# Which blocks of block 2's down projection use seven products: (7, 10, 12, 16, 18) becomes (7, 10, 12, 14, 16, 19)

## What was changed

In pair 0 of the second down projection the set of treated blocks gains block 14, and block 19 takes the place of block 18. Pair 1 and the first down projection keep their sets. Blocks 12 and 16 keep buffers of their own for the activation sums; the others of this projection take two buffers in turn, so 14 takes the buffer of 7, and 19 that of 10.

```diff
-D_SEVEN = (((3, 6, 8, 12, 14, 18), (3, 6, 8, 10, 12, 14, 16, 18)), ((7, 10, 12, 16, 18), (4, 7, 10, 12, 14, 16, 18)))
+D_SEVEN = (((3, 6, 8, 12, 14, 18), (3, 6, 8, 10, 12, 14, 16, 18)), ((7, 10, 12, 14, 16, 19), (4, 7, 10, 12, 14, 16, 18)))
 KEPT = (12, 16)
```

## What the kernel has to compute

```python
def conv_ffn(h, w_up, conv_w, conv_b, w_down):
    s = h.shape[1]
    u = h @ w_up
    ...
    gate, up = jnp.split(u, 2, axis=-1)
    return (jax.nn.silu(gate) * up) @ w_down
```

## The kernel as it stood

| what | value |
|---|---|
| time, median of 3 runs | 2393.08 us (2391.85 to 2393.77) |
| the profiled execution's own time | 2393.54 us |
| its span in the profile | 2391.7 us |
| PE busy | 2383.0 us (100%), 13209 matmuls |
| DVE (VectorE) busy | 1808.9 us (76%) |
| ACT (ScalarE) busy | 1352.2 us (57%) |
| chain of waits that ended last | PE 98%, ACT 1% |
| granted TensorE clock | 9 of 10 or more in all 40 slices |

### Profiler output for the unedited kernel

How to read it: one execution, slowest core, us unless ns; L and a number is a source line. 1 busy time by engine, 2 the same in 40 slices (tenths; PEclk the granted TensorE clock), 3 DMA queues, 4 the chain that set the end, 5 groups by cost and what they waited for, 6 DMA issues and landing times.

```text
span 2391.7 us, 36385 instructions
## 1 busy us (share of the span) xinstructions
PE 2383.0 (100%) x13209; PEld 2014.4 (84%) x13209; DVE 1808.9 (76%) x2308; ACT 1352.2 (57%) x1746; POOL 48.1 (2%) x107
## 2 busy tenths in 40 slices
PE   9999999999999999999999999999999999999999
PEld 8888888888888888888888888898888888888887
DVE  6578865888888889897568575577777677798975
ACT  5467744555555556556655455465555555565565
POOL 2300000000000000000000000000000000000000
PEclk9999999999999999999999999999999999999999
DMA  8654545566666655656665555656665665566664
GB/s 265 194 145 116 150 161 183 184 203 192 204 191 205 196 192 199 209 194 202 177 192 163 167 150 186 192 185 185 201 185 177 203 190 180 193 200 206 221 213 150
DMA packets 235266, 448.58 MB, mean 188 GB/s; under 512 B 14400, under 2 KB 31636, under 8 KB 234768
## 3 DMA queue, kind: packets, MB, share of 16 engines
q1 hardware_dynamic: 231712, 434.83, 58.1%
q0 software_dynamic: 3440, 12.21, 1.7%
HBM read 443.84 MB, written 3.15 MB: 187 GB/s over the span
## 4 chain that ended last, share of the span: by engine, by line
PE 98%; ACT 1%; DVE 0%; DMA 0%; issue 0%; SPq 0%; ACTq 0%; DVEq 0%
PE pg L3518 10%; PE pg L3516 10%; PE pg L3517 10%; PE pg L3033 9%; PE pg L3034 9%; PE pg L3035 9%; PE pt L3690 7%; PE pg L3690 6%; PE pg L3694 4%; PE pt L3694 4%; PE pg L3092 3%; PE pg L3093 3%; PE pg L3094 3%; PE pt L3516 2%; PE pt L3518 2%; PE pt L3517 2%
## 5 line engine op out<-in xcount | busy, mean ns | idle before, releaser
L845 ACT ACTIVATE whi<-raw 128x1024 fp32r<-128x1024 f32 (+3 forms) x787 | 804.9, 1032 | 719.8 <-PE pg L3035 278.6
L1780 DVE TENSOR_TENSOR wlo<-raw,whi 128x1024 fp32r<-128x1024 f32 (+3 forms) x731 | 861.3, 1190 | 459.6 <-ACT whi L845 457.7
L3690 PE MATMUL pt<-A,whi 128*128 128x512 f32 x704 | 244.8, 391 | 0.0
L3690 PE MATMUL pg<-A,whi 128*128 128x512 f32 x640 | 222.3, 391 | 0.0
L3033 PE MATMUL pg<-whi,A 128*128 128x512 f32 (+1 forms) x576 | 221.6, 385 | 0.0
L3035 PE MATMUL pg<-whi,A 128*128 128x512 f32 (+1 forms) x576 | 218.0, 379 | 0.0
L3034 PE MATMUL pg<-wlo,A 128*128 128x512 f32 (+1 forms) x576 | 218.0, 378 | 0.0
L3694 PE MATMUL pg<-A,wlo 128*128 128x256 f32 x704 | 197.3, 280 | 0.0
L3694 PE MATMUL pt<-A,wlo 128*128 128x256 f32 x704 | 197.1, 280 | 0.0
L3516 PE MATMUL pg<-whi,FH 128*128 128x512 f32 x462 | 180.1, 390 | 0.0
L3518 PE MATMUL pg<-whi,FL 128*128 128x512 f32 x462 | 179.8, 389 | 0.0
(11 more groups left out here) (673 smaller groups left out, 4650.9 us busy)
## 6 DMA issues: line engine op xcount, KB each, us to landing
raw<-w_up SPq DMA_DIRECT2D x264, 512.0 KB, 4.3
raw<-w_down SPq DMA_DIRECT2D x176, 512.0 KB, 4.4
raw<-w_in SPq DMA_DIRECT2D x151, 512.0 KB, 3.7
raw<-w_gate SPq DMA_DIRECT2D x88, 512.0 KB, 3.7
raw<-w_out SPq DMA_DIRECT2D x64, 512.0 KB, 4.1
raw<-w_ple_gate SPq DMA_DIRECT2D x32, 512.0 KB, 4.2
raw<-w_in SPq DMA_DIRECT2D x32, 388.0 KB, 3.2
raw<-w_in SPq DMA_DIRECT2D x16, 280.0 KB, 3.2
```

The costliest lines, as they stand in the source:

```text
L845: A(whi[:, n % RING, 0:w], raw[:, n % RING, 0:w], ACT.Copy).then_inc(hi_ready, 1)
L1780: V.tensor_tensor(wlo[:, n % RING, 0:w], raw[:, n % RING, 0:w], whi[:, n % RING, 0:w].bitcast(F32), ALU.subtract).then_inc(lo_ready, 1)
L3690: mm(o.rearrange("p (a n) -> p a n", a=2), wh, A2[:, :, kt, :], start=first, stop=False)
```

## Expected

The prediction took TensorE to bound the kernel, its matmuls 0.227 us apart without a gap. Its terms, 0.5 + 1.5 + 3.9 - 0.7 = +5.2 us, led to 2398.2 us, between 2396.0 and 2400.2.

## Measured

The kernel needs nearly the same time, 0.3% more.

The changed kernel takes 2400.82 us (median of 8 runs, 2398.61 to 2402.11) beside 2393.43 us for the kernel before (8 runs, 2391.85 to 2394.69): 7.4 us more, a ratio of 1.003 with a 95% interval of 1.0021 to 1.0039. It is slower by more than 0.2%.

A forecast was written before the change was run, and what follows sets the result against it.

The forecast's parts named there:

- the loss at the end of the pair: End of pair 0, 19 treated last: nothing hides VectorE's preparation of block 20, so TensorE waits 3.86 us.
- VectorE would be late at 14 (0.5 us) and 16 (1.5 us): Pair 0: treating 14 ends VectorE's rest, so block 14 comes 0.5 us late and 16 about 1.5 us.
- 0.68 us saved: TensorE in pair 0: one more treated block is 21 matmuls instead of 24, saving 0.68 us.
- The other way that the forecast named: Blocks 14 and 16: missed slack absorbs VectorE's lag, leaving +3.2 us, 2396.3 us; chance of within 0.2%: 0.37.
- the sum itself: Whole kernel: two late blocks plus the wait at the pair's end, less matmuls saved, give +5.2 us.
- Nothing gave the time back: Later stages: bound by TensorE too, so nothing there should give the loss back.

## Afterwards

### Why the change made the kernel slower, and by more than forecast

**The main cause.** With block 19 the last treated one, nothing is left on TensorE to hide the end of the pair. VectorE's program has the first sum of the finished products ahead of the activation group and the weights of block 20, so VectorE waits for TensorE to finish 19, and TensorE then waits for VectorE: 3.84 us idle, 4.0 us by the starts of the matmuls, and about 1.7 us more because the matmuls behind it ran slowly. With 19 in the place of 18 as the only change the kernel took 2399.43 us, beside 2392.80 before. With both new blocks, but block 20's weights and activation group moved ahead of VectorE's wait, it took 2393.71 us. Measured from block 12 of pair 0 to the transposes ahead of block 2 of pair 1, the stage that holds the change, the changed kernel takes 7.31 us more than before and the reordered one 1.55: the order of one engine's program at that place is worth 5.8 us of the 7.3.

**The forecast of the loss at the end of the pair (3.9 us) was right.** It was read off the kernel before: from the end of block 18's matmuls to the end of block 20's low weights went 3.86 us, which block 19 hid. From the end of block 19's matmuls to the end of block 20's low weights went 3.85 us now (2160.69 to 2164.54), and TensorE started 0.15 us after that: 4.0 us.

**The forecast that VectorE would be late at 14 (0.5 us) and 16 (1.5 us) was right.** VectorE needs 11.66 us for a treated block and its neighbour and TensorE 10.2 us; with 0.94 us of slack at block 12 and no rest at 14, the blocks came 0.68 and 1.33 us late. The sum, 2.0 us, is the forecast one; that the errors of the two, nearly 0.2 us each, cancel is luck. With 14 added and 18 kept, a third late block followed, 18, by 1.37 us, and the kernel took 2395.28 us, +2.5. In the changed kernel, where 18 is untreated, the sixth block costs about 2 us of waits for 0.68 us saved.

**The other way that the forecast named, that slack not seen would absorb this lag (2396.3 us in all), did not come.** Both waits stood in every kernel that treated 14 as well as 12 and 16.

**The step that failed is the sum itself, by a term that was left out.** The forecast, 2398.2 us, had the direction right and was 2.6 us short. Its sum, 0.5 + 1.5 + 3.9 - 0.7 = +5.2 us, takes TensorE to go on after each wait at the pace that it had before, 0.227 us a matmul. After the two short waits it nearly did. After the long one, in which it was idle for 3.84 us, the granted clock stood at the lower of its two levels (1.2 instead of 2.4 GHz): matmuls started some 0.43 us apart, the next nine steps took 3.72 us instead of 2.04, +1.68 us, and the granted clock among them was 0.50. With four zero-weight matmuls put in the wait, which came no sooner to its end, the clock stayed at 1.00, the stage was 1.61 us shorter, and the kernel took 2398.79 us beside 2400.82 (6.2 us over the kernel before instead of 7.4, a difference within the scatter). The page of the Trainium skill titled "TensorE: Matmul & The Clock Gate", in the section "What's actually happening", says that TensorE's clock is halved unless recent activity keeps it up. This case agrees: 0.50 behind the idle wait, 1.00 where the four matmuls filled it. With this term, and some 0.3 us of steps a little longer behind the waits, the stage comes to +7.31 us; the time is +7.4. The range, up to 2400.2 us, ended 0.6 us short for the same reason: no term of it allowed for a slower TensorE.

**Nothing gave the time back.** Behind the stage the changed kernel's profiled execution lost a further 0.5 us, where the forecast had none either way. With the four matmuls in the wait it lost none there (211.65 us, beside 211.64 before), so the 0.5 us is not shown to come of the change.

### What to carry to other kernels

Where one engine's program has work for the next block behind a wait for the last one, see in the trace what runs on the bound engine meanwhile; a change that takes this cover away turns the whole chain into a wait. Price a new wait of TensorE by its length and by the slow matmuls after it, if it is long enough that the clock falls. Here moving three pieces of preparation (an activation group and two weight steps) ahead of the wait took both away, but the extra treated block still gained nothing, because VectorE (11.66 us for a treated block and its neighbour), not TensorE (10.2 us), sets the pace of such blocks in a row.

### What the runs showed of the hardware

- TensorE's granted clock fell to the lower level after 3.84 us of idle time (both kernels whose profile has that wait), and matmuls of 512 columns then started 0.42 to 0.43 us apart instead of 0.227, for eight steps in each (one of the sixteen took 0.49 us). In the record the clock fell only after TensorE had resumed: 0.1 us after in the changed kernel, and 0.3 us after with 14 left out, where the first step still took 0.31 us. Idle times of 0.52, 1.18 and 1.21 us left it at the upper level.
- A float32 matmul of 512 columns is recorded twice, and eight of them took 6.46 us, 0.81 us each, up to the start of the next matmul, whose successor came 0.63 us later. The stage is 6.89 us longer than where no wait and no such matmuls stood between blocks 19 and 20 (70.32 beside 63.43 us), 0.86 us each. So the distance between the starts of two records is not the price of one instruction.
- After waits of 0.41 to 1.21 us, at the full clock, the first matmul is followed by the next one 0.30 to 0.31 us later instead of 0.227.
